# A third gate-up buffer in the residual's place, and three fixed experts instead of two

## The diff under test

x is multiplied by ALPHA in `out_route_stage`, tile by tile, and stored to DRAM beside h; when all of it is stored, its place in the on-chip memory becomes a third gate-up buffer. Three experts (0, 1, 2) are fixed, and the weights of all three are loaded within the routing stage. Gate-up and down weights both go round three buffers. After the product that uses the x buffer last, x is read back, behind the loads of the last weights. The classes of blocks move up by one: the sum goes from 88 strips per layer to 89.

```diff
--- before.py
+++ after.py
@@ -2604,8 +2604,8 @@
 N_GROUPS, PER_GROUP, N_EXPERTS, D_EXPERT, TOP_K = 4, 8, 32, 512, 2
 STRIP = 32
 QUARTERS = P // STRIP
-N_FIRST = 2
-WIDE_BLOCKS, MIDDLE_BLOCKS = 6, 18
+N_FIRST = 3
+WIDE_BLOCKS, MIDDLE_BLOCKS = 7, 19
 OVERFLOW = 20
 ROUND = 1.5 * 2.0 ** 23
 SHARED, EXTRA = N_FIRST, N_EXPERTS
@@ -2655,11 +2655,15 @@
 LOADS, TURNS, WEIGHTS = weights_in_turn()
 
 
-HALVED = (2, N_EXPERTS - 1)
+RING = 3
+HALVED = (RING, N_EXPERTS - 1)
 
 
 def last_use(n):
     return n + 1 == len(WEIGHTS) or WEIGHTS[n + 1] != WEIGHTS[n]
+
+
+LAST_X_TOK = max(n for n, w in enumerate(WEIGHTS) if w % RING == RING - 1)
 
 
 def out_route_stage(nc, m, l, a, ln_g, ln_b, gate, modulate, x_affine=None, begun=()):
@@ -2711,6 +2715,7 @@
     (y_ready, y_gated, y_taken, stats_ready, var_ready, ln_ready, root_ready, centred, x_done, scaled, h_done, turned,
      copied, h_stored, gate_ready, x_scaled, x_ready, logits_ready, hot_ready, ranked, exp_in, exp_out, placed, slots_summed,
      slots_ready, tokens_made, slots_copied, slots_spread) = (s[f"signal_{n}"] for n in range(28))
+    x_alpha, x_stored = s["signal_28"], s["signal_29"]
     rows_loaded, gate_loaded, shift_loaded, x_rows_loaded = s["loaded_a"], s["loaded_b"], s["loaded_c"], s["loaded_d"]
     w_loaded, bias_loaded, expert_loaded = s["loaded_e"], s["prefetched"], s["stored"]
     gathered = m.pool_dma[l]["gathered_a"]
@@ -2738,6 +2743,8 @@
                     load_gate_up(1)
                 sp.wait_ge(h_done, t + 1)
                 sp.dma_start(m.h_dram[t * P:(t + 1) * P, :], h[t % 2]).then_inc(h_stored, 16)
+                sp.wait_ge(x_alpha, t + 1)
+                sp.dma_start(m.x_dram[t * P:(t + 1) * P, :], m.x_tok[:, t, :]).then_inc(x_stored, 16)
                 sp.wait_ge(h_stored, 16 * (t + 1))
             def load_down(n, source):
                 sp.dma_start(experts.down[n], by_rows(source)).then_inc(expert_loaded, 16)
@@ -2746,7 +2753,10 @@
             load_down(1, a["moe_w_down_2"][l, 1])
             sp.wait_ge(logits_ready, NT)
             load_down(0, a["moe_w_down_2"][l, 0])
-            sp.wait_ge(expert_loaded, 96)
+            sp.wait_ge(x_stored, 16 * NT)
+            load_gate_up(2)
+            load_down(2, a["moe_w_down_2"][l, 2])
+            sp.wait_ge(expert_loaded, 16 * 3 * N_FIRST)
 
         @block.tensor
         def _(pe):
@@ -2851,8 +2861,8 @@
             dve.memset(by_tile[2][:, 0, :], 0.0)
             dve.tensor_tensor(earlier, m.const[:, K_UPPER:K_UPPER + P], ident(m), ALU.subtract)
             do(dve.tensor_scalar(before, iota[:, 0:N_EXPERTS], -1.0, float(ID_SHIFT - 1), ALU.mult, ALU.add))
-            dve.memset(before[:, 0:1], 2.0 ** 22)
-            dve.memset(before[:, 1:N_FIRST], 2.0 ** 21)
+            for e in range(N_FIRST):
+                dve.memset(before[:, e:e + 1], 2.0 ** (23 - e))
             dve.tensor_scalar(e_iota, iota[:, 0:N_EXPERTS], float(ID_SHIFT * (PER_GROUP + 1)), None, ALU.subtract)
             dve.wait_ge(tokens_made, 1)
             do(dve.tensor_copy(tokens, tokens_i))
@@ -2900,6 +2910,7 @@
                 dve.scalar_tensor_tensor(h[t % 2], scale_row, 1.0, x, ALU.add, ALU.mult).then_inc(scaled, 1)
                 dve.wait_ge(scaled, t + 1)
                 dve.tensor_tensor(h[t % 2], h[t % 2], shift_row, ALU.add).then_inc(h_done, 1)
+                dve.tensor_scalar(x, x, ALPHA, None, ALU.mult).then_inc(x_alpha, 1)
 
             def lowest(key, values, top):
 
@@ -3060,7 +3071,7 @@
     k4 = lambda v: v.rearrange("p (k n) -> p k n", n=D)
     unit = [work[:, n * SEQ:(n + 1) * SEQ] for n in range(20)]
     b = Places()
-    b.gate_up = [both(work[:, 12 * SEQ:20 * SEQ]), both(other)]
+    b.gate_up = [both(work[:, 12 * SEQ:20 * SEQ]), both(other), both(m.x_tok[:].rearrange("p a n -> p (a n)"))]
     b.down = [k4(here[:, 0:4 * SEQ]), k4(work[:, 8 * SEQ:12 * SEQ]), k4(work[:, 4 * SEQ:8 * SEQ])]
     b.x = [here[:, n * SEQ:(n + 1) * SEQ].rearrange("p (g n) -> p g n", g=QUARTERS) for n in (4, 5)]
     b.x_turned = [here[:, n * SEQ:(n + 1) * SEQ].rearrange("p (g k i) -> p g k i", g=QUARTERS, k=NK) for n in (6, 7)]
@@ -3109,7 +3120,7 @@
                     for g in range(strips[n]):
                         for j in range(QUARTERS):
                             last = pe.matmul(strip_sums(2 + 2 * (n % 2), tile[j])[:, g, :], b.x_turned[n % 2][:, g, k, :],
-                                             b.gate_up[weights[n] % 2][:, :, k, j * P:(j + 1) * P],
+                                             b.gate_up[weights[n] % RING][:, :, k, j * P:(j + 1) * P],
                                              start=(k == 0 and g % 2 == 0),
                                              stop=(k == NK - 1 and (g % 2 == 1 or g == strips[n] - 1)))
                 last.then_inc((half_used, up_ready)[half], 1)
@@ -3124,7 +3135,7 @@
                 for k in range(QUARTERS):
                     for j in range(QUARTERS):
                         last = pe.matmul(strip_sums(y_bank(n), tile[j])[:, g, :], b.act_turned[n % 2][:, g, k, :],
-                                         b.down[weights[n] % 3][:, k, j * 2 * P:(j + 1) * 2 * P],
+                                         b.down[weights[n] % RING][:, k, j * 2 * P:(j + 1) * 2 * P],
                                          start=(k == 0), stop=(k == QUARTERS - 1))
             last.then_inc(y_ready, 1)
 
@@ -3182,8 +3193,6 @@
                 turn_x(n + 2)
             if n:
                 take(n - 1)
-            if n_blocks > 1 and n < NT:
-                dve.tensor_scalar(m.x_tok[:, n, :], m.x_tok[:, n, :], ALPHA, None, ALU.mult)
         take(n_blocks - 1)
 
 
@@ -3196,7 +3205,8 @@
     x_turned, up_ready, y_ready, y_copied, tokens_ready, second_loaded, half_used = (
         s[f"signal_{n}"] for n in (0, 2, 5, 6, 7, 12, 13))
     gathered = (m.pool_dma[l]["gathered_a"], m.pool_dma[l]["gathered_b"])
-    gate_up_loaded, down_loaded = (s["loaded_a"], s["signal_8"]), (s["loaded_b"], s["signal_9"], s["signal_10"])
+    gate_up_loaded = s["loaded_a"], s["signal_8"], s["loaded_d"]
+    down_loaded, x_back = (s["loaded_b"], s["signal_9"], s["signal_10"]), s["loaded_f"]
     scattered = (m.pool_dma[l]["scattered_a"], m.pool_dma[l]["scattered_b"])
 
     def strips_before(n):
@@ -3217,25 +3227,24 @@
                 sources = [by_rows(source(w, name)) for name in ("gate", "up")]
                 if w not in HALVED:
                     for part in range(2):
-                        sp.dma_start(b.gate_up[w % 2][:, part, :, :], sources[part]).then_inc(gate_up_loaded[w % 2], 16)
+                        sp.dma_start(b.gate_up[w % RING][:, part, :, :], sources[part]).then_inc(gate_up_loaded[w % RING], 16)
                     return
-                for half, landed in enumerate((gate_up_loaded[w % 2], second_loaded)):
+                for half, landed in enumerate((gate_up_loaded[w % RING], second_loaded)):
                     k = slice(half * NK // 2, (half + 1) * NK // 2)
                     if w == HALVED[0]:
                         sp.wait_ge((half_used, up_ready)[half], 1)
                     for part in range(2):
-                        sp.dma_start(b.gate_up[w % 2][:, part, k, :], sources[part][:, k, :]).then_inc(landed, 16)
+                        sp.dma_start(b.gate_up[w % RING][:, part, k, :], sources[part][:, k, :]).then_inc(landed, 16)
 
             def load_down(w):
-                sp.dma_start(b.down[w % 3], by_rows(source(w, "down"))).then_inc(down_loaded[w % 3], 16)
+                sp.dma_start(b.down[w % RING], by_rows(source(w, "down"))).then_inc(down_loaded[w % RING], 16)
 
             def gate_up_used(n):
-                if last_use(n) and WEIGHTS[n] + 2 < N_EXPERTS:
+                if last_use(n) and WEIGHTS[n] + RING < N_EXPERTS:
                     if n:
                         sp.wait_ge(up_ready, n + 1)
-                    load_gate_up(WEIGHTS[n] + 2)
-
-            load_down(2)
+                    load_gate_up(WEIGHTS[n] + RING)
+
             for j in range(QUARTERS):
                 sp.dma_start(b.gate_row[j * STRIP:(j + 1) * STRIP, :],
                              gate[j * 2 * P:(j + 1) * 2 * P].partition_broadcast(STRIP)).then_inc(s["loaded_c"], 16)
@@ -3248,8 +3257,13 @@
                 if n + 1 < N_FIXED:
                     gate_up_used(n + 1)
                 sp.wait_ge(y_ready, n + 1)
-                if last_use(n) and WEIGHTS[n] + 3 < N_EXPERTS:
-                    load_down(WEIGHTS[n] + 3)
+                if last_use(n) and WEIGHTS[n] + RING < N_EXPERTS:
+                    load_down(WEIGHTS[n] + RING)
+                if n == LAST_X_TOK - 1:
+                    sp.wait_ge(up_ready, LAST_X_TOK + 1)
+                    for t in range(NT):
+                        sp.dma_start(m.x_tok[:, t, :], m.x_dram[t * P:(t + 1) * P, :]).then_inc(x_back, 16)
+            sp.wait_ge(x_back, 16 * NT)
             if ln_rows or columns:
```

(6 more changed lines are left out.)

## What the kernel has to compute

```python
def hierarchical_moe(h, w_group, b_group, w_expert, b_expert, w_gate, w_up, w_down):
    ...
    g_prob, g_idx = lax.top_k(pg, 1)
    ...
    e_prob, e_local = lax.top_k(jax.nn.softmax(le, axis=-1), TOP_K)   # TOP_K = 2
    e_prob = e_prob / e_prob.sum(-1, keepdims=True)
    gates = g_prob * e_prob
    experts = g_idx * EXPERTS_PER_GROUP + e_local
    ...
    def expert_block(args):
        xb, e = args
        return (jax.nn.silu(xb @ w_gate[e]) * (xb @ w_up[e])) @ w_down[e]
```

## The kernel as it stood

| | before |
|---|---|
| time, median of 3 (lowest, highest) | 4191.56 us (4191.27, 4194.77) |
| span of the profiled execution | 4187.4 us |
| TensorE busy | 3788.0 us (90%) |
| VectorE busy | 2228.9 us (53%) |
| read from memory, mean over the span | 625.33 MB; 163 GB/s read and written |
| loads of gate and up within the two experts' stages | 60 each, 2048 KB each |
| gathers and scatters of one strip | 176 and 176 |

### One profiled run, no edit

How to read it: one execution, slowest core, us unless ns; L and a number is a source line. 1 busy time by engine, 2 the same in 40 slices (tenths; PEclk the granted TensorE clock), 3 DMA queues, 4 the chain that set the end, 5 groups by cost and what they waited for, 6 DMA issues and landing times. The chain is left out here.

```text
span 4187.4 us, 79536 instructions
## 1 busy us (share of the span) xinstructions
PE 3788.0 (90%) x34174; PEld 2362.3 (56%) x34174; DVE 2228.9 (53%) x3320; ACT 1046.5 (25%) x1804; POOL 968.4 (23%) x740
## 2 busy tenths in 40 slices
PE   8999999889999898999998999758999999899973
PEld 4555664445556645656555667535666665566641
DVE  5666565666666655666665222125657776422214
ACT  3443233134432311222210000004444531000002
POOL 4333221133323201000001333211312200333320
PEclk9999999999999999999998999878999999999997
DMA  4333221333331214454525999971000121699995
GB/s 132 96 120 108 72 84 67 90 95 101 106 102 42 112 61 100 75 92 78 132 97 198 420 407 391 422 319 25 16 16 1 41 83 76 276 420 382 415 422 232
DMA packets 239721, 682.77 MB, mean 163 GB/s; under 512 B 60515, under 2 KB 163811, under 8 KB 211719
## 3 DMA queue, kind: packets, MB, share of 16 engines
q1 hardware_dynamic: 218951, 635.55, 42.8%
q0 software_dynamic: 16896, 33.63, 2.2%
q10 hardware_dynamic: 3520, 8.44, 0.5%
HBM read 625.33 MB, written 56.34 MB: 163 GB/s over the span
## 5 line engine op out<-in xcount | busy, mean ns | idle before, releaser
L3156 DVE TENSOR_TENSOR sb_work<-sb_work,ps 128x256 f32<-128x256 f32 (+2 forms) x66 | 33.7, 510 | 671.4 <-ACT sb_work L3143 671.4
L3143 ACT ACTIVATE sb_work<-ps 128x256 f32<-128x256 f32 (+2 forms) x66 | 30.1, 456 | 997.6 <-PE ps L3111 997.6
L3042 POOL DMA_INDIRECT scratch_y<-sb_work,sb_w_sums x176 | 176.3, 1002 | 160.5 <-DVE sb_work L3169 110.3
L3126 PE MATMUL ps<-sb_work 128*32 128x256 f32 x3776 | 212.6, 379 | 0.0
L3111 PE MATMUL ps<-sb_work,sb_mixT 128*32 128x256 f32 x3136 | 184.8, 398 | 30.3 <-DMA sb_work<-moe_w_up 25.2
L3111 PE MATMUL ps<-sb_work,sb_xT 128*32 128x256 f32 x3136 | 175.6, 384 | 29.1 <-DMA sb_work<-moe_w_up 23.7
L2542 DVE TENSOR_REDUCE sb_cols<-ps 128x1 f32<-128x1024 f32 x128 | 150.7, 1219 | 84.8 <-PE ps L2353 84.7
L3036 POOL DMA_INDIRECT sb_xT<-scratch_h,sb_slots x88 | 91.0, 1034 | 443.9 <-DVE sb_xT L3151 248.9
L3036 POOL DMA_INDIRECT sb_mixT<-scratch_h,sb_slots x88 | 91.0, 1034 | 427.1 <-DVE sb_mixT L3151 248.5
L576 PE MATMUL ps<-sb_xT,sb_work 128*128 128x512 f32 x384 | 180.1, 603 | 4.7 <-DVE sb_work L1311 4.7
L576 PE MATMUL ps<-sb_mixT,sb_work 128*128 128x512 f32 x384 | 178.4, 598 | 4.7 <-DVE sb_work L1311 4.7
(11 more groups left out here) (566 smaller groups left out, 7930.9 us busy)
## 6 DMA issues: line engine op xcount, KB each, us to landing
sb_work<-moe_w_down SPq DMA_DIRECT2D x42, 2048.0 KB, 21.0
sb_work<-moe_w_gate SPq DMA_DIRECT2D x30, 2048.0 KB, 8.4
sb_work<-moe_w_up SPq DMA_DIRECT2D x30, 2048.0 KB, 13.5
sb_xT<-moe_w_gate SPq DMA_DIRECT2D x15, 2048.0 KB, 7.9
sb_xT<-moe_w_up SPq DMA_DIRECT2D x15, 2048.0 KB, 12.4
sb_mixT<-moe_w_gate SPq DMA_DIRECT2D x15, 2048.0 KB, 7.6
sb_mixT<-moe_w_up SPq DMA_DIRECT2D x15, 2048.0 KB, 13.3
sb_work<-w_in SPq DMA_DIRECT2D x56, 512.0 KB, 5.0
```

The lines of the kernel that those rows point to most:

```text
L3042: return pool.indirect_dma_start(m.y_dram.rearrange("t (f n) -> (t f) n", f=QUARTERS), bass.IndirectOffsetOnAxis(index, 0), rows, None, bo ...
L3126: last = pe.matmul(strip_sums(y_bank(n), tile[j])[:, g, :], b.act_turned[n % 2][:, g, k, :], b.down[weights[n] % 3][:, k, j * 2 * P:(j + 1 ...
L3156: dve.tensor_tensor(act, act, strip_sums(2 + 2 * (n % 2))[:, 0:strips[n], P:2 * P], ALU.mult).then_inc(multiplied, 1)
```

## Expected

The prediction took the DMA engines to set the experts' stage's pace: 4192 us, less 20 us for loads leaving the saturated stretch, plus 1 us for TensorE's extra strip, gave 4173 us, range 4158 to 4200 us.

## On the chip

The kernel now needs 0.60% less time.

| | before | after |
|---|---|---|
| time, median (lowest to highest, runs) | 4192.85 us (4191.27 to 4194.77, 4) | 4167.73 us (4162.90 to 4171.73, 4) |
| ratio, 95% interval | | 0.9940 (0.9928 to 0.9951) |
| span of the profiled execution | 4187.4 us | 4160.9 us |
| first issue of the experts' stage to first load of the next stage, layer 0 | 2268.69 to 2802.28: 533.6 us | 2266.77 to 2786.97: 520.2 us |
| the same, layer 1 | 3600.56 to 4133.81: 533.3 us | 3586.24 to 4107.97: 521.7 us |

What follows compares the result with a forecast made beforehand.

Steps and rivals of the forecast that it cites:

- The step that failed first: Experts' stage: moving loads ahead takes 4.2 MB out of the saturated DMA stretch, 10 us per layer, 20 us in all.
- The step that failed second: Experts' stage, about 2500 to 2540: the DMA share dips to 0.88 with TensorE full; no time was assigned.
- The extra strip: Experts' stage: one more strip per layer costs TensorE about 5.5 us; fewer load waits about pay; 1 us off in all.
- The residual's way back: End of the experts' stage: the 4.2 MB reload, 10 us, queues behind the last weights and stays hidden.
- The 23.3 us of room: End of the experts' stage: time from the last product at 2778.97 to the next stage's first load at 2802.28.
- The store of the residual and the multiplication by ALPHA: Before the experts' stage: the store and eight multiplications lie in a stage where TensorE is full; no time was added.
- The rival: Experts' stage: expert 2, held to 96 rows, overflows; a block running alone gives about 4220 us; chance of slower 0.15.

## Looking back

### Why the prediction was right

The forecast was 4173 us, 19 us less; measured are 4167.7 us, 25.1 us less. The direction is right, and so is what bounds the stage, the stream of weights. That the size came out near is luck: one term was 6.5 us too large, and one of 13.7 us was missing.

- The main cause: the experts' stage ends when the last weights are in, and the change shortens that stream in two ways of equal weight. With the third expert's loads put back into the stage, and the third gate-up buffer kept, the kernel took 4181.2 us: moving them into the routing's tail, ahead of the stage, is worth 13.5 us. With the loads also held back as if there were two gate-up buffers, it took 4194.9 us: the third buffer is worth 13.7 us. Together that is 27.2 us off a kernel that is otherwise 2.0 us slower than before, by an amount that the measurement does not tell from nothing. The third buffer was taken away only with the loads put back; the other order was not run.
- The step that failed first: "What leaves the saturated stretch is 4.2 MB, 10 us per layer, twice: 20 us". It measured 13.5 us, not 20. The bytes do leave the stage and land ahead of it, but the stream then starves where it had been full. In the changed kernel the DMA share falls to 0.41 and 0.52 at 2288 to 2296, since the next gate-up buffer is free, and its load issued, only at 2292.95. By these shares 4.3 of the 10 us per layer are lost again; no run undid that alone. Before, the share there was full:

```profile
2288.00:2292.00 4.00, 4.00 (x84) 2.38 (x76) 0.00 (x0) 0.01 (x1) 1.67 (x2) 1.00 1.00 409
2292.00:2296.00 4.00, 4.00 (x80) 2.43 (x76) 2.97 (x3) 0.48 (x1) 0.00 (x0) 1.00 1.08 419
```

- The step that failed second: the dip of the DMA share to 0.88 about 2500 to 2540 was named and given no price. It is where one expert's weights serve two blocks and hold a buffer through both. From the shares of both layers of the kernel before, it is 14.0 us of idle DMA time, and the third buffer, which removes it, is worth 13.7 us. The two numbers are closer than they should be: holding the loads back also left about 6 us idle at the head of the stages, so the dip is some two thirds of the buffer's price, by an estimate from the shares.
- The extra strip was priced at 5.5 us per layer on TensorE and almost nothing in the sum. That holds, as far as one strip more can show it: with 90 strips per layer instead of 89 the kernel took 4169.2 us, 1.5 us more for both layers.
- The residual's way back was taken to be hidden behind the last weights. That holds: read back 24 us later (496.8 instead of 472.7 us after the stage's first issue) it left the time at 4168.4 us and the waits for the last weights about as they were (0.74 and 1.32 us instead of 1.49 and 1.19). The 23.3 us of room in the forecast were counted from the last gate-up product; two down products follow it, the later one at 2785.91 in the trace before.
- The store of the residual and the multiplication by ALPHA were taken to cost nothing. No run undid them alone; all that is left of the change when the moved loads and the third buffer are both undone is 2.0 us, with an interval that holds zero. What they cost by themselves stays open.
- The rival, an overflow block because expert 2 is held to 96 rows, did not come: gathers and scatters are 178 each, 89 strips per layer. That depends on the routing of these inputs and not on the mechanism.

### What to carry to other kernels

Where DMA bounds a stretch, price every DMA idle time within it, not only the bytes: here a third weight buffer, which filled 14 us of idle share where a buffer is held for two blocks and a few more at the head of the stages, was worth as much as moving a whole expert's load out (13.7 and 13.5 us). The Trainium skill, Perfetto Trace Analysis, "Optimization Strategy", says that a gap which repeats on the engine that should be saturated can mean too few buffers; here it was one dip of the DMA share per layer, and the third buffer closed it (0.88 before, 1.01 after). And a transfer is worth moving to a stretch where the engines are idle by share, not by GB/s: at the head of the stage, at 75 to 87 GB/s, the share was already over one half, and the third expert's loads put there gained nothing over their old place (4182.1 against 4181.2 us).

### What the runs showed of the hardware that was not expected

The sync engine itself can be held up by what it has issued before. In the run that issued the third expert's 6.3 MB at the start of the experts' stage, the small loads of layer 0 behind them kept it for 11.90 and 6.17 us, and the first weights for a freed buffer were issued 23.8 us after the stage's first issue, while the DMA share had fallen to 0.46 (2292 to 2296). The timeline of that kernel:

```profile
2271.43 0.33 SPq L3248 DMA_DIRECT2D sb_x_tok<-moe_w_gate  x1
...
2275.44 11.90 SPq L3255 DMA_DIRECT2D sb_cols<-ln_b  x1
2287.39 6.17 SPq L3255 DMA_DIRECT2D sb_cols<-scratch_mods  x2
2295.18 0.39 SPq L3236 DMA_DIRECT2D sb_work<-moe_w_gate  x1
```

In the changed kernel, without those 6.3 MB ahead, the same small loads are through in 0.58 and 3.14 us and the first weights go out 9.1 us after the stage's first issue; in the kernel before, with 2.1 MB ahead, they took 3.27 and 5.92 us. The eight issues of the residual's reload show the same: 21.88 us right behind the last weights, 5.11 us when issued 24 us later. But the length of the queue alone is not the measure: the 2 MB down weights of the changed kernel land 27.9 us after their issue in the median, and in the experts' stage of layer 0 none of these issues took over 0.36 us. So an issue is not always free, and what stands behind it in the sync engine's program comes late. What decides which issue is held was not tried.
